# Sparse attention on eight cores: which values may go ahead of scores, and the causal table's own count

### What is the reference?

```python
def hybrid_mixer(h, ...):
    proj = h @ w_in                                  # u, q, compressed/selected/window K and V, gates
    ...
    k_cmp = rms_norm(compress_blocks(kv4(kc), *cmp_k), kc_gain)
    attn_out = nsa_attention(q, k_cmp, v_cmp, k_sel, kv4(vsl), k_win, kv4(vw), gates)
    return jnp.concatenate([pool_out, attn_out], axis=-1) @ w_out

def block_fn(qb):                                    # 128 queries, 8 heads of 64 in 2 groups
    p_c = jnp.where(ok_c, jax.nn.softmax(s_c, axis=-1), 0.0)        # compressed branch
    o_c = jnp.einsum('bgrtn,bngd->btgrd', p_c.astype(v_cmp.dtype), v_cmp)
    imp = jnp.einsum('bgrtn,nj->bgtj', p_c, overlap)
    imp = jnp.where(causal, imp + FORCE_BONUS * forced, -1.0)
    top_val, top_idx = lax.top_k(imp, n_top)         # 16 blocks of 64 keys per query and group
    ...
    o_s = ...                                        # softmax over the selected blocks, times V
    o_w = ...                                        # softmax over the last 512 keys, times V
    return gblk[..., 0:1] * o_c + gblk[..., 1:2] * o_s + gblk[..., 2:3] * o_w

x = x + ga1 * hybrid_mixer(h, ...)
x = x + ga2 * (jnp.square(jax.nn.relu(h @ w_ff1[l])) @ w_ff2[l])
```

### What was edited?

`plan()` may place values nv in the slot behind scores m only if nv <= m-2, that is if their exponential is one for which scores m waited already; before, nv <= m was enough. The rule that values must come when PT runs out stays. The causal table t1t moves from the per-tile count to d_tab, is issued last of a tile's loads, behind the gates, and is waited for by VectorE's top-k alone; the first tile's gates are issued ahead of all loads of tile 1.

```diff
--- before.py
+++ after.py
@@ -1406,7 +1406,7 @@
             e.dma_start(out=m.KW0[g][b:b + 64, off:off + n, :],
                         in_=m.kw_scr[s0:s0 + n, b:b + 64, :].rearrange("s p t -> p s t")).then_inc(m.d_la0, 16)
         e.dma_start(out=m.vwb0[:, off:off + n, :], in_=m.vw_scr[s0:s0 + n, :, :].rearrange("s p d -> p s d")).then_inc(m.d_la0, 16)
-    e.dma_start(out=m.t1t[:], in_=m.t1_d[0, :, :]).then_inc(m.d_la0, 16)
+    e.dma_start(out=m.t1t[:], in_=m.t1_d[0, :, :]).then_inc(m.d_tab, 16)
 
 
 CM_ROWS = ((2, 0), (2, 1), (1, 0), (0, 7), (1, 7), (14, 7), (15, 7))
@@ -1579,11 +1579,11 @@
             while True:
                 vk, vu = TILE[nv]
                 v_ready = 1e9
-                if nv <= m:
+                v_must = nv <= m and (m - nv >= NPT - 1)
+                if nv <= m - 2 or v_must:
                     v_ready = exp_end[nv]
                     if vu in (0, len(SEL[vk])) and nv:
                         v_ready = max(v_ready, osb_end[(vk, 0) if vu else (vk - 1, 1)])
-                v_must = nv <= m and (m - nv >= NPT - 1)
                 p_ready, c = 1e9, 0.0
                 if side:
                     s, j, c, _ = side[0]
@@ -1671,7 +1671,7 @@
     NEED = [max([j + 1 for j in range(max(0, f - 3), f) if set(uses(FS[j])) & set(uses(FS[f]))] or [0]) for f in range(len(FS))]
 
     def n_la(k):
-        return 2 * (2 if KMAX[k] < 7 else 1) + 2 * (2 if KMAX[k] < 7 else 1) + 2 + (4 if ORDER[k] == 0 else 2) + (2 if ORDER[k] == 0 else 1) + 1
+        return 2 * (2 if KMAX[k] < 7 else 1) + 2 * (2 if KMAX[k] < 7 else 1) + 2 + (4 if ORDER[k] == 0 else 2) + (2 if ORDER[k] == 0 else 1)
 
     LA = [16 * sum(n_la(j) for j in range(k % 2, k + 1, 2)) for k in range(NOWN)]
 
@@ -1699,9 +1699,10 @@
                 e.dma_start(out=KW[p][g][b:b + 64, off:off + n, :],
                             in_=m.kw_scr[s0:s0 + n, b:b + 64, :].rearrange("s p t -> p s t")).then_inc(q, 16)
             e.dma_start(out=vwb[p][:, off:off + n, :], in_=m.vw_scr[s0:s0 + n, :, :].rearrange("s p d -> p s d")).then_inc(q, 16)
-        if k >= 1:
-            e.wait_ge(v_topk, 2 * k)
-        e.dma_start(out=t1t[:], in_=m.t1_d[i, :, :]).then_inc(q, 16)
+
+    def sp_t1(e, k):
+        e.wait_ge(v_topk, 2 * k)
+        e.dma_start(out=t1t[:], in_=m.t1_d[ORDER[k], :, :]).then_inc(m.d_tab, 16)
 
     def sp_gates(e, k):
         i, p = ORDER[k], k % 2
@@ -1715,11 +1716,12 @@
 
     def sp(e):
         for k in range(NOWN):
+            if k == 0:
+                sp_gates(e, 0)
             if k + 1 < NOWN:
                 sp_load_a(e, k + 1)
-                if k == 0:
-                    sp_gates(e, 0)
                 sp_gates(e, k + 1)
+                sp_t1(e, k + 1)
             if k >= 1:
                 sp_store(e, k - 1)
             if k == 13:
@@ -1875,7 +1877,7 @@
         return runs
 
     def pe(e):
-        e.wait_ge(d_tab, 160)
+        e.wait_ge(d_tab, 176)
         e.wait_ge(g_z, 1)
         for s in FIRST:
             pe_step(e, s)
@@ -2050,13 +2052,13 @@
                                            op1=ALU.add).then_inc(f_rel, 1)
             if what == "topk" and every_block(k):
                 a = 64 * (1 - n) + 32
-                e.wait_ge(d_la[p], LA[k])
+                e.wait_ge(d_tab, 160 + 16 * (k + 1))
                 e.tensor_scalar(out=mb[:, :, a:a + 32], in0=t1t[:].rearrange("p (a c) -> p a c", c=32), scalar1=0.0, scalar2=NEG,
                                 op0=ALU.is_lt, op1=ALU.mult).then_inc(v_topk, 1)
             elif what == "topk":
                 e.wait_ge(f_rel, FI["head", k, 4 * n + 3] + 1)
                 if n == 0:
-                    e.wait_ge(d_la[p], LA[k])
+                    e.wait_ge(d_tab, 160 + 16 * (k + 1))
                 after_own()
                 own(e.tensor_tensor(out=vv[:], in0=imp[:], in1=t1t[:], op=ALU.add))
                 after_own()
```

### What does the profiler show before the change?

One profiled execution on the slowest core, in us unless ns is written; L12 is line 12 of the kernel. 1 busy time (PEld: TensorE's weight loads), 2 busy tenths in 40 slices (PEclk: granted clock), 3 DMA queues, 4 the chain that ended last, 5 costly groups with the idle time before them and its releaser, 6 DMA issues. The chain is left out here.

```text
span 2777.9 us, 59536 instructions; the slowest of 8 cores (2750.5 to 2777.9 us)
## 1 busy us (share of the span) xinstructions
PE 2269.3 (82%) x20232; PEld 1145.7 (41%) x20232; DVE 1152.5 (41%) x2491; ACT 1751.7 (63%) x2572; POOL 531.1 (19%) x442
## 2 busy tenths in 40 slices
PE   2697888887956788888887887888887779999999
PEld 1254444444423344444443444444443335444444
DVE  4454544555744212121221312322343445766676
ACT  0566655665535799999998898899887733112111
POOL 0112443432031001414213032130000011122110
PEclk8798888987978999999999999999999989999999
DMA  8999999993622102121102011110004043222202
GB/s 229 216 207 192 209 194 203 213 200 95 152 68 44 30 2 42 50 45 47 50 17 50 17 48 40 30 40 23 20 20 109 17 133 101 51 53 69 49 13 122
DMA packets 284471, 243.75 MB, mean 88 GB/s; under 512 B 208546, under 2 KB 241842, under 8 KB 283860
## 3 DMA queue, kind: packets, MB, share of 16 engines
q1 hardware_dynamic: 264660, 195.63, 30.9%
q0 software_dynamic: 19520, 44.31, 7.0%
HBM read 189.34 MB, written 25.45 MB: 77 GB/s over the span
## 5 line engine op out<-in xcount | busy, mean ns | idle before, releaser
L1915 ACT ACTIVATE PT<-bk 128x1024 bf16<-128x1024 f32 x1168 | 1147.4, 1026 | 208.1 <-PE bk L1772 169.6
L1772 PE MATMUL bk<-MQ,KTx 128*128 128x512 bf16 x2176 | 658.6, 383 | 16.2 <-DVE MQ L2084 9.5
L1794 PE MATMUL bk<-Vreg,PT 128*128 128x65 bf16 x8704 | 439.4, 193 | 179.4 <-ACT PT L1915 157.8
L1794 PEld LDWEIGHTS bk<-Vreg,PT 128*128 128x128 bf16 x8704 | 348.8, 97 | 506.4 <-issue 461.3
L2035 DVE TENSOR_SCALAR rsc<-bk 128x1 f32<-128x1 f32 x128 | 20.1, 157 | 732.1 <-PE bk L1818 722.0
L588 PE MATMUL bk<-Wkv,xT 128*128 128x512 bf16 (+1 forms) x1024 | 240.2, 387 | 102.2 <-DMA xT<-xn 87.4
L2286 ACT ACTIVATE rst<-bk 128x512 f32<-128x512 f32 x128 | 76.6, 598 | 351.2 <-PE bk L2235 321.3
L2250 PE MATMUL bk<-W2b,hid 128*128 128x512 bf16 x1024 | 222.3, 379 | 0.0
L698 ACT ACTIVATE xjunk<-Woutb 128x1024 bf16<-128x1024 f32 x128 | 135.6, 1060 | 109.3 <-DMA Woutb<-xr 97.9
L2364 DVE TENSOR_TENSOR KTx<-bk,KTx 128x512 f32<-128x512 f32 x256 | 175.9, 691 | 40.3 <-DVE KTx L2364 30.2
L588 PEld LDWEIGHTS bk<-Wkv,xT 128*128 128x128 bf16 x1024 | 107.4, 109 | 202.7 <-issue 139.0
(11 more groups left out here) (243 smaller groups left out, 2782.3 us busy)
## 6 DMA issues: line engine op xcount, KB each, us to landing
Woutb<-xr SPq DMA_DIRECT2D x128, 512.0 KB, 5.8
wld<-w_ada POOLq DMA_DIRECT2D x64, 256.0 KB, 2.9
Vreg<-w_ff SPq DMA_DIRECT2D x32, 512.0 KB, 3.6
KTx<-xr SPq DMA_DIRECT2D x16, 512.0 KB, 5.7
out<-KTx SPq DMA_DIRECT2D x16, 512.0 KB, 2.7
KTx<-w_ada SPq DMA_DIRECT2D x2, 2048.0 KB, 20.8
xt_scr<-xT SPq DMA_DIRECT2D x16, 256.0 KB, 5.7
KTx<-w_in POOLq DMA_DIRECT2D x16, 256.0 KB, 7.7
```

The source lines that it names most:

```text
L1772: mm = e.matmul(o, lhsT=lk, rhs=MQ[p][g][:, s_ // 16, :], start=True, stop=(mk is None))
L1794: mm = e.matmul(OB[g][:, r * 65:(r + 1) * 65], lhsT=PT[n % NPT][:, h * 128:(h + 1) * 128], rhs=rv, start=False, stop=(idx == nb - 1 and r ...
L1915: e.activation(out=PT[n % NPT][:], in_=SC[n % 2][:], func=AF.Exp).then_inc(a_e, 1)
```

### How fast was the old version?

| | us |
|---|---|
| median of 3 executions (lowest to highest) | 2784.88 (2777.37 to 2818.76) |
| time of the profiled execution | 2778.99 |
| its span (slowest of 8 cores; the fastest 2750.5) | 2777.9 |
| TensorE matmul busy | 2269.3 (82%) |
| ScalarE busy | 1751.7 (63%) |
| VectorE busy | 1152.5 (41%) |
| exponentials of the units (L1915), 1,168 | 1147.4, idle before them 208.1 |
| scores (L1772) | 658.6 |
| values (L1794) | 439.4, idle before them 179.4 |

### What did the forecast say?

The prediction took ScalarE's exponentials to set attention's pace, each pair delayed 0.21 us by values ahead of scores. It summed 2785 - 75 - 6 = 2704 us, 8 times in 10 between 2675 and 2750 us.

### What happened to the run time?

The kernel now needs 3.5% less time.

The kernel after takes 2686.51 us (median; 2683.10 to 2687.61), the one before 2785.17 us. The ratio is 0.9653 with a 95% interval of 0.963 to 0.9675: faster by 3.5%.

What follows compares the result with a forecast made beforehand.

Steps and rivals of the forecast that it cites:

- 81 us in all: Whole kernel: predicted gain, 75 us of ScalarE idle time plus 6 us for the causal table and earlier first gates.
- the 75 us for the loop: Attention: values leave the path to the next scores, 2.15 to 1.91 us a pair; two thirds of 114.5 us idle won.
- the third that stays: Attention: the part of ScalarE's 114.5 us idle before exponentials, 900 to 2050 us, not counted as won back.
- a margin of 0.03 us: Attention, each pair of exponentials: new loop of 1.91 us against 1.94 us for two exponentials, so little slack.
- pieces of side work packed by estimates that are too short: Attention: chunks, heads, masks packed between values by too short latency estimates; a slot with two pieces still delays its scores.
- 6 us on the causal table's own count and the early gates: Compressed scores no longer wait for the table: 6 us won of a 31.8 us wait and of earlier first gates.
- The danger it named: Attention: trailing values free accumulators and PT buffers later; 5 us lost per tile and only 65 us won would give 2800 us.

### Why was the prediction right in direction and cause, and which term was too small?

**The cause.** In attention ScalarE's exponentials set the pace, and they were held up once in two by the order on TensorE. TensorE issued 986 of 1,168 blocks of values right behind the end of their own exponential and ahead of the scores that waited for the same event. The scores so came 0.24 us later (one block of values), and the loop over one pair of PSUM banks was 0.20 (wait) + 0.24 (values) + 0.59 (scores) + 0.15 + 0.97 us (exponential) = 2.15 us against 1.94 us for two exponentials. With values behind the scores the same sum is 1.91 us, under ScalarE's own pace, and ScalarE runs up to 33 exponentials without a gap, 0.96 us each. ScalarE's idle time before them fell from 208.1 to 106.5 us on one and the same core, and the kernel from 2785.17 to 2686.51 us.

**That the loop, and not something beside it, was the cause** is shown from both sides. With the plan of before and only the values moved across the next scores the kernel reached 0.9707 of its time (interval 0.9645 to 0.9768), and attention was as long as with the rule itself and all side work planned anew: 1335.6 and 1335.1 us in the mean of the eight cores, 1425.6 us before. With values as late as in the changed kernel, but made to wait for the exponential that the next scores wait for, and put ahead of them, the pair was back at 2.15 us and the kernel took 2811.91 us, where the kernel before took 2784.02 us.

**The size.** The prediction counted 81 us in all; 98.7 were measured. The term that was too small is the 75 us for the loop, two thirds of 114.5 us, ScalarE's idle time behind scores in 900 to 2050 us of core 3. For that stretch the two thirds held: the same units were done by about 1950 us after the change, with 27.8 + 11.7 = 39.5 us of such idle time, 75.0 us less. The stretch was too short, as attention goes on to 2233 us. From 900 us to its end the same core has 133.0 + 20.5 = 153.5 us before and 36.3 + 17.3 = 53.6 us after. Before:

```profile
  PE bk L1772: 133.0, 421
  PE bk L1774: 20.5, 31
```

After:

```profile
  PE bk L1774: 36.3, 63
  PE bk L1776: 17.3, 29
```

That is 99.9 us gone, but not all of it is won: before the side exponentials (those of the next tile's compressed scores) 15.6 us now stand from 900 us on, where 1.0 us stood. At some tile changes it is the wait of before in another place: 8.95 us stood before a unit's exponential at 2122.77 us, 6.96 us before a side one at 2018.46 us now. Net, 85 of 153.5 us came back, 55% and not two thirds; with the base of the whole stage two thirds would have been 102 us. The other part that the sum lacked is the overlap: exponentials that follow each other without a gap cost less each, which took their busy time from 1147.4 to 1131.0 us. 85 + 16 = 101 us is nearly all of the 102.4 us by which attention became shorter on that core; over the eight cores it is 90.6 to 102.6 us.

The Trainium skill, "ScalarE: Activation LUTs", section "What ACT_TABLE_LOAD costs", gives 186 ns + 0.833 ns an element for such an instruction and an overlap of about 93 ns back to back; an estimate from it is 1,039 ns for 1,024 elements, 946 ns in a row. The trace agrees within 2%: 1.02 us for a lone one, 0.96 us each in a row of 33.

**What was left over.** The prediction gave two reasons for the third that stays: a margin of 0.03 us, and pieces of side work packed by estimates that are too short. The rows show the rest elsewhere than in the steady loop: gaps of 0.3 to 0.6 us where masked scores take two matmuls more, and of several us at the ends of short tiles, as 6.96 and 3.73 us on core 3 near 2018 and 2071 us, each ended by compressed scores. These had themselves waited for a load of their tile, 6.11 and 2.88 us:

```profile
2016.44 0.59 PE L1805 MATMUL bk<-MQ,KC 128*128 128x512 bf16 x1 [6.11 <-DMA vwb<-vw_scr]
...
2018.46 1.02 ACT L1908 ACTIVATE PTc<-bk 128x1024 bf16<-128x1024 f32 x1 [6.96 <-PE bk L1807]
```

So what holds ScalarE up longest at these tile changes is the next tile's loads, for which no term of the prediction stood in what is left. The packing of the side work isn't shown to matter. With all pieces planned anew under the rule, ScalarE's idle time before the units' exponentials was 20.2 us lower than with the old places and only the values moved, and before the side exponentials it was 19.8 us higher. No run gave the planner other latencies, so how much they cost stays open.

**The table.** The prediction put 6 us on the causal table's own count and the early gates. Alone, they gave 2777.49 and 2783.24 us where the kernel before took 2781.29 to 2791.81 us on the same chip, and the rule for values without them already gave 0.9661 against 0.9653 for both. So the times do not show 6 us. The traces, one execution of each kernel, point that way: with the table out of the count the window values, the load before it, end the wait of the compressed scores, and on core 3 it fell from 31.8 to 28.0 us with the old order of values and from 39.2 to 33.5 us with the new one; attention became 3.3 and 5.3 us shorter in the mean of the eight cores. The prediction's reasoning held: most of the wait that stood at the table's load was for the whole set of loads. A wait is put down to what came last; taking that one away uncovers the next.

**The danger it named**, that trailing values hold up the accumulators and PT buffers, did not come at a lag of two: TensorE waited for the copy of the accumulators for 4.6 us (3.2 us before). Where values of the same lag were put between the wait and the scores it was 12.6 us. The PT buffers did not set the pace even at a lag of three (nv <= m-3), where ScalarE was busy 195.4 of 200 us in steady attention and waited behind values for 4.3 us in the whole span.

### What carries over to other kernels?

Where an in-order engine serves a faster-turning partner, write down the loop through one buffer, event by event: wait, everything issued between the wait and the work that the partner needs, that work, the way back. Whatever is not needed for it belongs behind it, even if it is ready at the same event; here 0.24 us in the wrong place cost 0.21 us in each pair, and moving the values alone took 2.9% off the kernel. The Trainium skill, "Perfetto Trace Analysis", section "Optimization Strategy", says that the same gap repeated on the engine that should be saturated can mean that there isn't enough SBUF or PSUM for the next tile (buffer count, tile sizes). In this trace the gap of 0.21 us repeated pair after pair, and with the order of values alone changed, on the same two pairs of banks, the gaps behind plain scores fell from 429 to 96. When sizing such a gain, add up the idle time over the whole stage, not over the stretch that was looked at.

### What was not expected of the hardware?

When values stand behind scores, the first of their eight weight loads begins while the scores still run, and the other seven come with the values' matmuls. From the first to the last it is 0.49 us, not 0.31 us as where values start a wait:

```profile
1301.41 0.49 PEld L1796 LDWEIGHTS bk<-Vreg,PT 128*128 128x128 bf16 x8
...
1301.63 0.28 PEld L1796 LDWEIGHTS bk<-Vreg,PT 128*128 128x128 bf16 x7
```

The second row is the same group without its first load, which takes 0.10 us. A single load is no longer than before (98 ns in the mean, 97 before), but the early one overlaps with no other, so that eight fill 0.38 us of the row of weight loads. On the page the busy share of PEld rose from 41 to 45% with the same 20,232 loads; so more busy time of that row was not more work. The values' matmuls take 0.41 us, not 0.40; over the whole span of core 3 their busy time rose by 4.2 us (439.4 to 443.6), on an engine that doesn't set the pace.
